# A decoder block on eight cores: from token-major norms with transposes to a feature-major layout

## The edit

x and p come from the host with features on the partitions, and the result goes back so; h, n and every projection are feature-major, with no transpose left. An RMSNorm is a square on ScalarE for each chunk of 128 features, a running sum over the 16 chunks (VectorE for the first norm, GpSimd for the others), one float32 matmul with a matrix of ones, which leaves the sum over the partitions in all of them, and Ln and Exp(-0.5 ...) on ScalarE. The LayerNorm sums are taken in the same way. The first three pairs of B projections run on x times its gain, without the norm's factor; the first pair accumulates chunk by chunk as x lands; VectorE multiplies their results by the factor. From w_o on, each stage takes the first 512 tokens and then the other 512, with weights stationary; the norm's sums of one half are taken while TensorE has matmuls of the other. All eight PSUM banks rotate. Convolutions run one projection later than before, and w_ple_proj and p are loaded in one piece each.

The diff, cut (removed lines are those of the kernel above):

```diff
-    for i in range(4):
-        put(cols(B_ORDER[4 * i:4 * i + 4]))
+    for j in range(NJ):
+        put(cols([("gg", j), ("gv", j)]))
...
-    x_d = nc.dram_tensor("x_ext", [TE, D], F32, kind="ExternalInput").ap()
+    x_d = nc.dram_tensor("x_fm", [128, KC * TE], F32, kind="ExternalInput").ap()
+    bank_at = {k: i % 8 for i, k in enumerate(keys)}
...
+        def conv_b(j):
             pe.wait_ge(pool_done, POOL["dg", j])
+            pe.wait_ge(dve_done, DVE["um", j] if j < NRAW else DVE["u", j, 2])
             for tt in range(2):
                 base = HALO + tt * 512 - 30
+                free_bank("cv", j, tt)
+                group(ps("cv", j, tt)[:, :], 31, lambda k: dg_[j % 2][:, k, :],
+                      lambda k: ub_[j % 3][:, base + k:base + k + 512]).then_inc(pe_done, PE.now("cv", j, tt))
...
+        def sum_over_d(name, tt, acc):
+            free_bank(name, tt)
+            pe.matmul(ps(name, tt)[:, :], lhsT=ones32, rhs=acc, start=True, stop=True).then_inc(pe_done, PE.now(name, tt))
+
+        for kc in range(KC):
+            if kc % 4 == 0:
+                pe.wait_ge(w0_in[kc // 4], 16)
+            pe.wait_ge(dve_done, DVE["xg", kc])
+            for g in ("gg", "gv"):
+                w = w_b(g, 0)
+                for i, (c0, n) in enumerate(TT3):
+                    r = pe.matmul(ps(g, 0, i)[:, 0:n], lhsT=w[:, kc, :], rhs=xg[:, kc, c0:c0 + n],
+                                  start=(kc == 0), stop=(kc == KC - 1))
+                    if kc == KC - 1:
+                        r.then_inc(pe_done, PE.now(g, 0, i))
+        wait_ring("B0")
+        in_proj_b("gg", 1, 0, xg)
+        pe.wait_ge(pool_done, POOL["ones",])
+        pe.wait_ge(dve_done, DVE["acc", KC - 1])
+        for i, (c0, n) in enumerate(TT3):
+            free_bank("st1", i)
+            pe.matmul(ps("st1", i)[:, 0:n], lhsT=ones32, rhs=acc1[:, c0:c0 + n], start=True,
+                      stop=True).then_inc(pe_done, PE.now("st1", i))
+        for i in (1, 2):
+            in_proj_b("gg", 1, i, xg)
+        for i in range(3):
+            in_proj_b("gv", 1, i, xg)
+        wait_ring("B1")
+        for g in ("gg", "gv"):
+            for i in range(3):
+                in_proj_b(g, 2, i, xg)
+        pe.wait_ge(dve_done, DVE["n1", KC - 1])
+        for g in ("gg", "gv"):
+            for i in range(3):
+                in_proj_b(g, 3, i, nT)
...
+        for j in range(3):
+            conv_b(j)
+        for j in range(4, NJ):
+            wait_ring(f"B{j // 2}")
...
+            conv_b(j - 1)
...
+            if j == 0:
+                conv_b(NJ - 1)
+            if j == 1:
+                pe.wait_ge(dve_done, DVE["sq", NJ - 1])
+                for k in range(4):
+                    src = (sumv, sumq)[k // 2][:, (k % 2) * 512:(k % 2 + 1) * 512]
+                    free_bank("lnst", k)
+                    pe.matmul(ps("lnst", k)[:, :], lhsT=ones32, rhs=src, start=True,
+                              stop=True).then_inc(pe_done, PE.now("lnst", k))
...
+            if j >= 1:
+                conv_a(j - 1)
...
+        for tt in range(2):
+            pe.wait_ge(pool_done, POOL["m", 15, tt])
...
+                if tt == 1 and c == 1:
+                    pe.wait_ge(pool_done, POOL["acc2", 15, 0])
+                    sum_over_d("st2", 0, accn_[0])
...
+            def gate_up(tt):
+                ts_ = slice(tt * 512, (tt + 1) * 512)
+                if b == 0:
+                    pe.wait_ge(dve_done, DVE["n2", 15, tt])
+                for cc in range(4):
+                    cs = slice(cc * 128, (cc + 1) * 128)
+                    free_bank("fg", b, cc, tt)
+                    group(ps("fg", b, cc, tt)[:, :], 16, lambda k: wg[:, k, cs],
+                          lambda k: n23[:, k, ts_]).then_inc(pe_done, PE.now("fg", b, cc, tt))
+                    if tt == 0 and cc == 0:
+                        wait_ring(f"FU{b}")
+                    free_bank("fu", b, cc, tt)
+                    group(ps("fu", b, cc, tt)[:, :], 16, lambda k: wu[:, k, cs],
+                          lambda k: n23[:, k, ts_]).then_inc(pe_done, PE.now("fu", b, cc, tt))
+                    if b == 0 and tt == 0 and cc == 0:
+                        pe.wait_ge(pool_done, POOL["acc2", 15, 1])
+                        sum_over_d("st2", 1, accn_[1])
+                    if last and tt == 1 and cc == 1:
+                        pe.wait_ge(pool_done, POOL["acc3", 15, 0])
+                        sum_over_d("st3", 0, accn_[0])
...
+            wait_ring(f"FG{b}")
+            gate_up(0)
+            if last:
+                down(0)
+                gate_up(1)
+            else:
+                gate_up(1)
+                down(0)
+            down(1)
...
+            pe.wait_ge(dve_done, DVE["n3", 15, tt])
...
+                if tt == 0 and c == 2:
+                    pe.wait_ge(pool_done, POOL["acc3", 15, 1])
+                    sum_over_d("st3", 1, accn_[1])
+                if tt == 1 and c == 1:
+                    pe.wait_ge(pool_done, POOL["acc4", 15, 0])
+                    sum_over_d("st4", 0, accn_[0])
+        pe.wait_ge(pool_done, POOL["acc4", 15, 1])
+        sum_over_d("st4", 1, accn_[1])
...
+        def rstd(st, ln, r, tt):
+            act.wait_ge(pe_done, PE[st, tt])
+            act.activation(out=rn_[tt], in_=ps(st, tt)[:, :], func=AF.Ln, bias=epsr, scale=1.0 / D).then_inc(act_done, ACT.now(ln, tt))
+            act.wait_ge(act_done, ACT[ln, tt])
+            act.activation(out=rn_[tt], in_=rn_[tt], func=AF.Exp, scale=-0.5).then_inc(act_done, ACT.now(r, tt))
...
+        def unscale(k, j, raw, evicted):
+            dve.wait_ge(act_done, evicted)
+            dve.tensor_tensor(out=raw, in0=raw, in1=r1, op=ALU.mult).then_inc(dve_done, DVE.now(k, j))
+
+        def u_raw(j):
+            dve.wait_ge(act_done, ACT["sig", j])
+            dve.wait_ge(dve_done, DVE["vr", j])
+            dve.scalar_tensor_tensor(out=ub_[j], in0=rawv_[j], scalar=prm[:, P_BV + j:P_BV + j + 1], in1=rawg_[j],
+                                     op0=ALU.add, op1=ALU.mult).then_inc(dve_done, DVE.now("u", j))
+            dve.wait_ge(dve_done, DVE["u", j])
+            dve.tensor_tensor(out=ub_[j][:, 0:HALO], in0=ub_[j][:, 0:HALO], in1=hmask, op=ALU.mult).then_inc(dve_done, DVE.now("um", j))
+
+        def norm1(kc):
+            dve.scalar_tensor_tensor(out=nT[:, kc, :], in0=xs[:, kc, :], scalar=prm[:, G_MIX + kc:G_MIX + kc + 1], in1=r1,
+                                     op0=ALU.mult, op1=ALU.mult).then_inc(dve_done, DVE.now("n1", kc))
...
+        def scale_h(name, r, c, tt, gain, out):
+            dve.wait_ge(act_done, ACT[r, tt])
+            dve.scalar_tensor_tensor(out=out, in0=h[:, c, tt * 512:(tt + 1) * 512], scalar=prm[:, gain + c:gain + c + 1],
+                                     in1=rn_[tt], op0=ALU.mult, op1=ALU.mult).then_inc(dve_done, DVE.now(name, c, tt))
...
+        for kc in range(KC):
+            dve.wait_ge(x_in[kc], 16)
+            dve.tensor_scalar(out=xg[:, kc, :], in0=xs[:, kc, :], scalar1=prm[:, G_MIX + kc:G_MIX + kc + 1], scalar2=None,
+                              op0=ALU.mult).then_inc(dve_done, DVE.now("xg", kc))
+            if kc >= 1:
+                dve.wait_ge(act_done, ACT["sq1", kc])
+                if kc >= 2:
+                    dve.wait_ge(dve_done, DVE["acc", kc - 1])
+                dve.tensor_tensor(out=acc1, in0=acc1, in1=sqx_[kc % 2], op=ALU.add).then_inc(dve_done, DVE.now("acc", kc))
+        dve.wait_ge(act_done, ACT["exp1",])
+        unscale("gr", 0, rawg_[0], ACT["rg", 0, 2])
+        unscale("vr", 0, rawv_[0], ACT["rv", 0, 2])
+        norm1(0)
+        norm1(1)
+        u_raw(0)
+        for kc in range(2, KC):
+            norm1(kc)
+        for j in (1, 2):
+            unscale("gr", j, rawg_[j], ACT["rg", j, 2])
+            unscale("vr", j, rawv_[j], ACT["rv", j, 2])
+            u_raw(j)
...
+        for c in range(16):
+            scale_h("out", "r4", c, 1, G_FIN, h[:, c, 512:1024])
...
+        def taps(j):
+            pool.tensor_tensor(out=dg_[j % 2], in0=ident.unsqueeze(1).to_broadcast([128, 31, 128]),
+                               in1=prm[:, P_CW + j * 31:P_CW + (j + 1) * 31].unsqueeze(2).to_broadcast([128, 31, 128]),
+                               op=ALU.mult).then_inc(pool_done, POOL.now("dg", j))
...
+        def sum_squares(name, sq, tt):
+            for c in range(1, 16):
+                pool.wait_ge(act_done, ACT[sq, c, tt])
+                if c >= 2:
+                    pool.wait_ge(pool_done, POOL[name, c - 1, tt])
+                pool.tensor_tensor(out=accn_[tt], in0=accn_[tt], in1=sqb_[c % 2], op=ALU.add).then_inc(pool_done, POOL.now(name, c, tt))
+
+        for q in range(4):
+            pool.dma_start(out=ring[0][:, q * 1024:(q + 1) * 1024], in_=w_d[:, q * 1024:(q + 1) * 1024]).then_inc(w0_in[q], 16)
...
+        pool.wait_ge(x_in[6], 16)
+        pool.dma_start(out=ring[0][:, 4096:8192], in_=w_d[:, 4096:8192]).then_inc(ring_in[0], 16)
```

(294 more changed lines are left out.)

1157 lines of the change are left out of this document (492 added, 665 removed).

## The program it belongs to

```python
n = rmsnorm(h, g_mix)                                   # h = x : (8192, 2048)
a_h, a_b, a_c, glu_v, glu_g, gate_a, gate_b = split(n @ w_in)   # 5 x 1024, 2 x 2048
y_a = (a_b * causal_dwconv3(a_c * a_h)) @ w_out_a
u = (glu_v + bv) * sigmoid(glu_g + bg)
v = silu(layernorm(causal_dwconv31(u) + b))
y_b = v @ w_pw_b + b_pw_b
h = h + (sigmoid(gate_a) * y_a + sigmoid(gate_b) * y_b) @ w_o
n2 = rmsnorm(h, g_ffn)
h = h + (silu(n2 @ w_gate) * (n2 @ w_up)) @ w_down      # 2048 -> 5632 -> 2048
n3 = rmsnorm(h, g_ple)
h = h + sigmoid(n3 @ w_ple_gate) * (p @ w_ple_proj)     # p : (8192, 256)
return rmsnorm(h, g_final)
```

## Where the time went without the edit

| | before |
|---|---|
| time, median of 3 (range) | 2090.54 us (2090.51 to 2090.62) |
| profiled execution: its own time / span of its slowest core | 2091.06 / 2089.5 us |
| spans of the eight cores | 2082.4 to 2089.5 us, granted clock 0.990 to 0.993 |
| busy: TensorE / VectorE / ScalarE / GpSimd | 1946.3 / 535.4 / 287.7 / 235.5 us |
| chain that ended last, TensorE's share | 89% |
| DMA in the first fortieth of the span | 252 GB/s |
| one weight load of 2 MB in SBUF (4 MB read), issue to landing | 16.5 us |
| TensorE's last matmul ends / the span ends | 2073.7 / 2089.5 us |

### Profiler output for the unedited kernel

How to read it: one execution, slowest core, us unless ns; L and a number is a source line. 1 busy time by engine, 2 the same in 40 slices (tenths; PEclk the granted TensorE clock), 3 DMA queues, 4 the chain that set the end, 5 groups by cost and what they waited for, 6 DMA issues and landing times.

```text
span 2089.5 us, 23612 instructions; the slowest of 8 cores (2082.4 to 2089.5 us)
## 1 busy us (share of the span) xinstructions
PE 1946.3 (93%) x9500; PEld 943.4 (45%) x9664; DVE 535.4 (26%) x703; ACT 287.7 (14%) x400; POOL 235.5 (11%) x228
## 2 busy tenths in 40 slices
PE   2299999999999999989999999999999999999997
PEld 2155554555444444434444444444444444444443
DVE  4000000212111111114241431423404324135315
ACT  5000112111111111003300000000000000003414
POOL 3222210112011111100000000000000000000233
PEclk9999999999999999999999999999999999999998
DMA  9621112233335344764252642624426326232243
GB/s 252 139 41 31 26 26 41 41 71 61 81 61 91 64 88 76 138 159 81 61 91 41 111 76 45 121 39 83 81 41 121 69 53 111 40 57 46 61 91 161
DMA packets 15738, 165.55 MB, mean 79 GB/s; under 512 B 1776, under 2 KB 2928, under 8 KB 3440
## 3 DMA queue, kind: packets, MB, share of 16 engines
q0 software_dynamic: 10224, 133.17, 35.5%
q1 hardware_dynamic: 5408, 30.86, 4.3%
HBM read 288.80 MB, written 8.39 MB: 142 GB/s over the span
## 4 chain that ended last, share of the span: by engine, by line
PE 89%; DMA 4%; issue 2%; another core or an unknown queue 2%; DVE 1%; ACT 1%; SPq 0%; POOL 0%; DVEq 0%; ACTq 0%; POOLq 0%
PE bank L555 87%; DMA big<-x_ext 4%; PE bank L570 1%; PE bank L615 1%; PE bank L616 1%; DVE big L971 0%; ACT big L867 0%; DVE big L906 0%; DVE big L1009 0%; DVE big L1016 0%; DMA out<-big 0%; SPq L1123 0%; SPq L1112 0%; DVE big L888 0%
## 5 line engine op out<-in xcount | busy, mean ns | idle before, releaser
L555 PE MATMUL bank<-big 128*128 128x512 bf16 (+1 forms) x9020 | 1880.5, 368 | 40.5 <-DVE big L971 12.3
L555 PEld LDWEIGHTS bank<-big 128*128 128x128 bf16 x9184 | 898.1, 98 | 1018.7 <-issue 45.1
L977 DVE TENSOR_TENSOR big<-big,bank 128x512 f32<-128x512 f32 x352 | 240.2, 686 | 71.1 <-PE bank L555 71.1
L971 DVE TENSOR_TENSOR big<-bank,big 128x512 bf16<-128x512 f32 x88 | 60.9, 692 | 551.5 <-PE bank L555 551.5
L842 ACT ACTIVATE big<-bank 128x512 f32<-128x512 f32 x88 | 52.5, 597 | 836.7 <-PE bank L555 836.7
L1028 POOL DMA_DIRECT2D big<-wflat x71 | 39.5, 556 | 1057.6 <-PE bank L555 1057.6
L570 PE MATMUL bank<-big 128*128 128x128 bf16 x400 | 38.6, 266 | 72.9 <-DVE big L897 37.8
L1084 POOL TENSOR_TENSOR big<-big 128x512 bf16<-128x512 f32 x32 | 40.4, 1262 | 287.4 <-DVE big L948 287.4
L1060 POOL TENSOR_TENSOR big<-big 128x3968 bf16<-128x3968 bf16 x8 | 54.5, 6815 | 146.6 <-PE bank L555 136.3
L570 PEld LDWEIGHTS bank<-big 128*128 128x128 bf16 x400 | 32.7, 121 | 80.6 <-issue 78.1
L906 DVE SCALAR_TENSOR_TENSOR big<-bank,big 128x352 bf16<-128x352 f32 x24 | 14.0, 583 | 205.1 <-PE bank L555 205.1
(11 more groups left out here) (62 smaller groups left out, 373.1 us busy)
## 6 DMA issues: line engine op xcount, KB each, us to landing
big<-wflat POOLq DMA_DIRECT2D x51, 2048.0 KB, 16.5
big<-wflat POOLq DMA_DIRECT2D x16, 1536.0 KB, 12.3
big<-x_ext SPq DMA_DIRECT2D x16, 1024.0 KB, 22.5
out<-big SPq DMA_DIRECT2D x8, 1024.0 KB, 3.9
big<-gains SPq DMA_DIRECT2D x4, 1024.0 KB, 15.8
big<-p_c SPq DMA_DIRECT2D x1, 1024.0 KB, 77.3
big<-wflat POOLq DMA_DIRECT2D x4, 256.0 KB, 5.2
big<-x_ext SPq DMA_DIRECT2D x1, 256.0 KB, 4.3
```

What stands on the lines that cost most here:

```text
L555: r = pe.matmul(out, lhsT=l, rhs=rh, start=(i == 0), stop=(i == len(pairs) - 1))
L971: dve.tensor_tensor(out=f3[:, cc, tt * 512:(tt + 1) * 512], in0=banks[bank_of["fu", b, cc, tt]][:, :], in1=sl_[it % 2], op=ALU.mult).then_ ...
L977: dve.tensor_tensor(out=h[:, t, cols], in0=h[:, t, cols], in1=banks[bank_of["fd", b, t, n]][:, :], op=ALU.add).then_inc(dve_done, 1)
```

## Timing with the edit

The kernel now needs 4.5% less time.

| | before | after |
|---|---|---|
| time, median | 2090.58 us (2090.51 to 2090.97) | 1998.01 us (three at 1995.88 to 1998.29, one at 2168.7) |
| ratio | | 0.9553, 95% interval 0.9535 to 0.9572 |
| span of the slowest core | 2089.5 us | 1996.2 us |
| start until the projections run | 93.1 us | 50.5 us, first pair accumulated |
| from there to the first gate matmul of the feed-forward part | 913.8 us | 849.0 us |

A forecast was written before the change was run, and what follows sets the result against it. TensorE was taken to bound every stage (1946.3 of 2089.5 us busy). Gains of 51, 28 and 59 us against costs of 11, 8, 14 and 14 made -91 us, so about 2000 us, range 1978 to 2026.

The forecast's parts named there:

- the joins: Between stages: TensorE waits about 14 us for FU0, and 14 at both later norms, the first norm and the taps.
- the start: Before the first projection: projecting as chunks of x land ends the first accumulation at 56 us, 51 us gained.
- LayerNorm sums: Stretch from 329.76 to 357.77 us: 32 fp32 matmuls on TensorE go, 28 us gained; 13 in the whole kernel cost 11.
- Later transposes: After the start: 256 of 400 transposes go, 25 us, plus some 9 us of idle time.
- The waits before the down projections: Before each down projection: waits of 12.3 us in all are covered by work put between.
- those before the long convolutions: Before each long convolution: waits of 9.8 us in all are covered by work put between.
- covered waits: Before down projections (12.3 us) and long convolutions (9.8 us): work put between covers these waits.
- columns: In ah and ac: the input loses 10 columns, 3 us gained.
- The tail: Behind the last matmul: partition sum, Ln, Exp and sixteen scalings take 24 us where 15.8 stand, 8 us paid.
- The strongest way to be slower: At every join: VectorE and GpSimd become the limits, costing 110 us more, 2110 us; slower given 0.04.

## Review

### Why the prediction came out right

The forecast was 2000 us in 1978 to 2026, and 1998.01 was measured. The mechanism was right, TensorE's products staying almost the same (busy 1946.3 us before, 1911.7 after) while the time between them shrinks; but the joins were priced too low and the start too low as well, and that the two almost cancelled was luck. FU0 below is the load of the up weights of the first feed-forward block; a join is a place where TensorE, going from one stage to the next, waits for a norm or a load.

**Main cause.** The kernel is 93 us faster because three serial stretches in which TensorE had no projections to do went, at the start, at the LayerNorm sums and at the two later norms with their transposes; the largest of them is the start. The chain before has the first projection at 93.1 us; after, the first pair is already accumulated at 50.5, with 96 matmuls (about 14 us) done: 57 us in all, of the 93.3 us net. More than half of it is p, not x. With p alone sent feature-major and loaded late, the kernel before took 2057 to 2061 us, some 32 us less, because p's load, 77.3 us to landing, had held TensorE 37.8 us for a tensor needed 1800 us later. TensorE's first projection began at 56.2 us there, 37 us earlier, and some 6 came back: the next to arrive late was the halo mask, for which VectorE stood until 74.4 us. The changed kernel loads that mask behind the first chunk of x. Holding the accumulation back in the changed kernel cost 15 us, so following x chunk by chunk is worth that much.

**The start: 51 us forecast, 57 measured.** The step blamed the transposes for the late first projection; 37.8 us of it was the wait for p ahead of the sixteen transposes of p, which the step does not name. And it priced 4 MB of weights as sharing the queues ahead of the end, hence 56 us. In the changed kernel half of them are issued behind the seventh chunk of x only; the last x landed at 41.6 us, and VectorE's two passes (0.76 and 1.25 us, 1.85 from chunk to chunk) ended the stretch at 50.5.

**LayerNorm sums: 28 forecast, 28 measured** (31.4 us from the last convolution to the next projection before, 3.4 of matmuls after; the forecast read the stretch from 329.8 us, the second of its 32 matmuls). Taking 28 of the 32 float32 matmuls out of the kernel before saved 23 to 24 us by itself. A float32 matmul of 512 columns took 0.86 us; all sums of the changed kernel take 11.6 us where 11 were forecast.

**Later transposes: 34 forecast.** Leaving out both later norms in the kernel before saved 24 us and brought a new wait of 6.1 with it, so about 30. The waits before the down projections fell from 12.3 to 2.2 us and those before the long convolutions from 9.8 to none, as forecast.

**A gain the sum lacked: 8.5 us.** Before, TensorE waited that long for the reload of x within w_o. In the changed kernel the first chunks are reloaded as soon as the gate's last matmul is done; VectorE still waits 9.8 us for them in w_o, but TensorE has no such wait. That the two more banks make the difference is likely and was not tested.

**The mis-sized step: the joins, 28 us forecast (14 for FU0, 14 for all others), about 45 by an estimate from the rows.** The waits alone are 33.3 us: 9.3 for FU0, less than forecast, and 24.0 at the others, 8.0 at the first norm, 5.7 and 6.4 at the two halves of the second, 3.9 at the third. And a wait of this length costs more than itself, which the sum did not price. After the 9.3 us wait the granted clock reads 0.50, the 1.2 GHz level, and 16 matmuls take 6.5 us. The same number at the pace of the 96 that follow would take 3.5 (columns: start, us, instruction):

```profile
899.54 5.24 PE L636 MATMUL bank<-big 128*128 128x512 bf16 x16 [5.72 <-DVE big L1069]
...
914.11 6.48 PE L636 MATMUL bank<-big 128*128 128x512 bf16 x16 [9.32 <-DMA big<-wflat]
...
921.28 20.88 PE L636 MATMUL bank<-big 128*128 128x512 bf16 x96
...
948.58 4.00 PE L636 MATMUL bank<-big 128*128 128x512 bf16 x9 [6.42 <-DVE big L1069]
```

At that pace the rows behind the 5.7 and 6.4 us waits are 1.8 and 2.0 us too long, and behind the wait at the third norm 54 matmuls take 14.55 us in place of 11.8.

The stretch in the table by windows (window, us, busy us of PE, PEld, DVE, ACT, POOL, then clock, DMA share, GB/s):

```profile
880.00:890.00 10.00, 10.00 (x49) 4.51 (x47) 4.05 (x6) 1.89 (x3) 3.79 (x3) 1.00 0.01 2
890.00:900.00 10.00, 4.28 (x20) 1.78 (x19) 6.36 (x8) 1.26 (x2) 4.83 (x6) 0.80 0.00 1
900.00:910.00 10.00, 4.79 (x16) 1.64 (x14) 0.00 (x0) 1.88 (x2) 0.00 (x0) 0.84 1.08 177
910.00:920.00 10.00, 5.89 (x15) 2.06 (x16) 0.00 (x0) 0.00 (x0) 0.00 (x0) 0.50 0.99 154
920.00:930.00 10.00, 10.00 (x46) 4.54 (x45) 2.17 (x4) 4.48 (x5) 0.00 (x0) 1.00 1.00 167
```

Two of the joins were removed one at a time. Issuing FU0's load six chunk sums earlier on GpSimd took away the 9.3 us wait and 11.6 us of time (1986.42 us); in the traces the join is 11.0 us shorter. Moving VectorE's u of the first pair behind the norm took away the 8.0 us wait and 10.2 us (1987.78 us); in the traces the stretch is 10.6 us shorter. The two were not tried together. Both waits came from the order of an in-order queue, not from a transfer or a computation that is too long: GpSimd could not issue the load ahead of its last sum, and VectorE stood 8.3 us at a product whose sigmoid ScalarE held behind copies. The 1.7 and 2.6 us beyond the waits agree with the lower clock behind them, though that share was not isolated. With 33.3 us of waits and some 12 of slower matmuls behind them (3.0, 2.6, 1.8, 2.0 and 2.8) the joins cost about 45 us, an estimate, 17 more than forecast. The start (6) and the reload (8.5) made up for most of that. The terms do not close: -57 (start), -28 (LayerNorm), -30 (later norms), -20 (covered waits), -3 (columns, as forecast and not measured by itself), -8.5 (reload), +6 (sums outside LayerNorm and tail), +9 (tail) and +45 make -86.5 of the -93.3 us. Of the 7 us left, some 5 are slower matmuls behind waits that went: before, the first 96 took 16.3 us in place of 14, and 34 behind the reload of x 10.2 in place of 7.4 (granted clock 0.68). Some 2 us stay without a row that names them.

The Trainium skill, page "TensorE: Matmul & The Clock Gate", section "What's actually happening", says that the array's clock has a throttled level of 1.2 GHz and a full one of 2.4 GHz, and that idleness brings the first back. The trace agrees: the granted clock reads 1.00 from 880 to 890 us, ahead of the joins, and 0.50 from 910 to 920, where the 9.3 us wait ends.

**The tail: 24 us forecast, 24.9 measured.** Its pieces are in the chain: a wait of 5.3 us for the last sum of squares, 2.06 for the matmul with ones, 2.7 for the loading of a table, Ln and Exp, 10.7 for sixteen scalings, and the last store.

**The strongest way to be slower, 2110 us,** had VectorE and GpSimd limit every join. They did so at five places, for 33 us of waits and about 45 in all, not 110.

### What to carry to other kernels

Ask of every load that TensorE waits for at the start when its data is first needed; here one small tensor, waited for 1800 us early, was a third of the whole gain, at the cost of a few lines. When work is arranged in halves so that a norm runs under other matmuls, walk each in-order queue across the join: one blocked instruction ahead of a load or a scaling gives back what the overlap won. Price a wait of TensorE of some 4 to 9 us at its length plus the slower matmuls behind it, here 2 to 3 us.

### What the runs showed of the hardware

VectorE and GpSimd stopped each other behind the first norm. While GpSimd multiplies the taps (L1229), a product of VectorE on 1056 columns takes 7.52 us, the same product of the next pair 1.32 us soon after, and a product of 32 columns 6.62 us, later 0.19 (the changed kernel):

```profile
88.80 16.66 POOL L1229 TENSOR_TENSOR big<-big 128x3968 bf16<-128x3968 bf16 x2 [6.27 <-DVE big L1032]
...
91.26 7.52 DVE L1026 SCALAR_TENSOR_TENSOR big<-big 128x1056 bf16<-128x1056 f32 x1 [0.27 <-ACT big L855]
98.89 6.62 DVE L1029 TENSOR_TENSOR big<-big 128x32 bf16<-128x32 bf16 x1
...
108.12 1.32 DVE L1026 SCALAR_TENSOR_TENSOR big<-big 128x1056 bf16<-128x1056 f32 x1 [0.27 <-ACT big L855]
109.54 0.19 DVE L1029 TENSOR_TENSOR big<-big 128x32 bf16<-128x32 bf16 x1
```

The extra 6.2 and 6.4 us are close to the length of a whole GpSimd instruction (median 6.82), and TensorE did not wait for it here. The other way round, the first of the two taps products, begun 0.2 us behind two products of VectorE (2.42 us together), took 8.86 us. The Trainium skill, page "SBUF — State Buffer", section "Who interferes with whom", says that the port pair that VectorE and GpSimd share is an exclusive lock, that a VectorE instruction with two SBUF inputs contends with a GpSimd instruction that reads SBUF, and that the order of issue decides which of them blocks. The rows agree: each time the instruction that began later took longer than its like without the other.
